# A hybrid decoder layer on eight cores: Q, K and V projected token-major in the feed phase

### Which function is being tuned?

```python
xn = rms_norm(x, norm_g)                                  # x: (1, 2048, 1024)
proj = xn @ w_in                                          # 1024 -> 3328
q, k, v, g_attn, b_gate, c_gate, h_in, g_conv = split(proj, [512,128,128,512,512,512,512,512])
q, k = partial_rope(q, pos), partial_rope(k, pos)         # first 16 of the 64 of each head
attn = sliding_window_sink_attention(q, k, v, sinks)      # window 128, 8 query heads, 2 key/value heads
y_attn = attn * silu(g_attn)
y_conv = b_gate * causal_short_conv(c_gate * h_in, conv_w) * silu(g_conv)    # width 3
h = x + concat([y_attn, y_conv]) @ w_out
out = rms_norm(h, final_g)
```

### What was edited?

- Six items are now worked tile by tile in the feed phase: K, V and the four Q. x comes with its halo. The operands change places: 128 tokens of x are stationary, and the weights of two items (256 columns) or four (512) move. The outputs are token-major: K and V side by side in three banks, one for each 128 tokens (`kv_out`), Q in two (`q_out`). The pieces are 11, the later ones of two tiles of k; the weights of piece 1 are issued by ACT, and the small constants behind piece 3 by SP.
- ACT squares x itself in two halves, DVE folds each half twice (`add_squares`), and six matmuls with one column add them; the halo's own split, squares and reduction and the squares of rows are gone.
- r is multiplied in when ACT copies K, V and Q out (a factor for each token, which is a partition now). DVE rotates the first 16 columns of each head (`rotate`): four operations for K and four for each block of Q, with a table of 16 rows that PE transposes (`turn_ropes`). PE transposes K (3) and Q (8), V no more. The high and low parts are read from PSUM.
- x_own, the rows for the residual sum, comes at slot 28 in two halves, into buffers of Q's rows and of the probabilities. There are 8 raw buffers instead of 6. Five more buffers share memory.
- The items have a new order, ACT splits five slots ahead instead of four, and the slots of all steps are new.

```diff
-ITEMS = [('Q', 0), ('Q', 1), ('Q', 2), ('Q', 3), ('G', 0), ('G', 1), ('K', 0), ('V', 0), ('H', 0), ('C', 0), ('H', 1), ('B', 0), ('C', 1), ...
+ITEMS = [('K', 0), ('V', 0), ('Q', 0), ('Q', 1), ('Q', 2), ('Q', 3), ('G', 0), ('H', 0), ('C', 0), ('G', 1), ('H', 1), ('C', 1), ('G', 2), ...
-FIRST = 4
+FIRST = 6
-RAW = 6
+RAW = 8
-HI_AHEAD = 4
+HI_AHEAD = 5
-K_SPREAD_SLOT = 10
-QK_SLOT = [11, 13, 16, 18]
+K_OUT_SLOT = 5
+Q_OUT_SLOT = [6, 8]
+K_TURN_SLOT = 9
+Q_TURN_SLOT = [8, 11]
+Q_LOW_SLOT = [12, 12]
+QK_SLOT = [13, 14, 16, 19]
 # SP
+                sp.dma_start(x[:, k0:k1], x_t[:, k0:k1]).then_inc(x_piece_in[i], 16)
+                if i != 1:
+                    sp.dma_start(w_raw[:, j0:j1, rows], w_items[j0:j1, :, rows]...).then_inc(w_piece_in[i], 16)
+                if j == ROWS_SLOT:
+                    sp.wait_ge(q_turned, BLOCKS)
+                    sp.dma_start(h[0], x_own[0]).then_inc(x_own_in, 16)
+                    sp.wait_ge(p_turned, UNITS)
+                    sp.dma_start(h[1], x_own[1]).then_inc(x_own_in, 16)
 # POOL
-            pool.tensor_tensor(rope_t[:, :, :], rope_t[:, :, :], r_all..., ALU.mult).then_inc(rope_scaled, 1)
-            pool.tensor_tensor(v_raw, v_raw, r_all[:, :], ALU.mult).then_inc(v_scaled, 1)
 # ACT
+            def square_half(i):
+                act.activation(squares[i]..., x[:, i * KT // 2:(i + 1) * KT // 2], ACT.Square, scale=D_MODEL ** -0.5)
+            def k_out():
+                act.wait_ge(r_done, 1)
+                for b in range(TILES):
+                    act.activation(k_rows[:, b], kv_out[b][:, 0:P], ACT.Copy, scale=r[:, b:b + 1]).then_inc(k_copied, 1)
 # DVE
+            def add_squares(i):
+                dve.tensor_tensor(squares[i][:, 0:2 * W], squares[i][:, 0:2 * W], squares[i][:, 2 * W:], ALU.add)
+                dve.tensor_tensor(square_sums[:, i], squares[i][:, 0:W], squares[i][:, W:2 * W], ALU.add)
+            def rotate(rows, first, heads, b0, b1, copied, steps, done):
+                dve.tensor_tensor(a, src, cos, ALU.mult)
+                dve.tensor_tensor(b[:, :, :, 0:HALF], src[:, :, :, HALF:], sin[:, :, :, 0:HALF], ALU.mult)
+                dve.tensor_tensor(b[:, :, :, HALF:], src[:, :, :, 0:HALF], sin[:, :, :, HALF:], ALU.mult)
+                dve.tensor_tensor(src, a, b, ALU.add)
+            def low_q(b):
+                dve.wait_ge(q_hi, 2 * (b + 1))
+                for e, (src, dst) in enumerate(((lo, hi), (hi, lo))):
+                    ins = dve.tensor_tensor(q_st[dst, e::2, b * P:(b + 1) * P], q[src], q_st[src, e::2, ...], ALU.subtract)
 # PE
-                            for n, (w, v) in enumerate(PASSES):
-                                mm = pe.matmul(bank(j), w_split[:, j, w, k * P:(k + 1) * P],
-                                               (x_hi, x_lo)[v][:, k, HALO:], ...
+                        for b in range(TILES) if j0 == 0 else range(1, TILES):
+                            for n, (v, w) in enumerate(PASSES):
+                                mm = pe.matmul(dst, (x_hi, x_lo)[v][:, k, b * P:(b + 1) * P],
+                                               w_split[:, j0:j1, w, k * P:(k + 1) * P], ...
+                if IN.index(ITEMS[j]) - FIRST == 1:
+                    pe.wait_ge(rope_copied, 1)
+                if IN.index(ITEMS[j]) - FIRST == 2:
+                    pe.wait_ge(k_copied, TILES)
+                    pe.wait_ge(v_lo, TILES)
+            def sums():
+                pe.wait_ge(half_added, 2)
+                for b in range(TILES):
+                    for i in range(2):
+                        mm = pe.matmul(sums_of[:, b:b + 1], square_sums[:, i, b * P:(b + 1) * P], ones[:, :], ...)
```

More of the change, by code:

```diff
@@ L120 @@
 STEPS_ROPE = 4
+ROPE_AFTER = 3
+HALF = ROT_DIM // 2
+ROPES = TILES * 2 * ROT_DIM
 STEPS_CONV = CONV_K
@@ new lines, in q_rows_out, with high_k @@
+            def q_rows_out(b):
+                act.wait_ge(proj_done, FIRST)
+                act.wait_ge(r_done, 1)
+                act.activation(q_rows[:, b], q_out[b], ACT.Copy, scale=r[:, 1 + b:2 + b]).then_inc(q_copied, 1)
+            def high_k():
+                act.wait_ge(k_turned, 1)
+                for half in range(2):
+                    for kv in range(N_KV_HEADS):
+                        to = kv ^ half
+                        ins = act.activation(k_st[to * HEAD_DIM:(to + 1) * HEAD_DIM, 2 * kv],
+                                             k_turned_to[kv * HEAD_DIM:(kv + 1) * HEAD_DIM], ACT.Copy)
+                    ins.then_inc(k_hi, 1)
@@ L1029, in sums @@
             def sums():
-                pe.wait_ge(halo_added, 1)
-                pe.matmul(halo_sums, halo_square_sum[:, :], ones[:, :], start=True, stop=True).then_inc(summed, 1)
+                pe.wait_ge(half_added, 2)
+                for b in range(TILES):
+                    for i in range(2):
+                        mm = pe.matmul(sums_of[:, b:b + 1], square_sums[:, i, b * P:(b + 1) * P], ones[:, :],
+                                       start=i == 0, stop=i == 1)
+                mm.then_inc(summed, 1)
             def spread_r():
@@ L1125, in _ @@
             pe.wait_ge(consts_made, 5)
+            turn_ropes()
             for s in range(FIRST, N - LAST):
```

440 lines of the change are left out of this document (226 added, 214 removed).

### What does the profiler show before the change?

How to read it: one execution, slowest core, us unless ns; L and a number is a source line. 1 busy time by engine, 2 the same in 40 slices (tenths; PEclk the granted TensorE clock), 3 DMA queues, 4 the chain that set the end, 5 groups by cost and what they waited for, 6 DMA issues and landing times.

```text
span 140.5 us, 2732 instructions; the slowest of 8 cores (136.4 to 140.5 us)
## 1 busy us (share of the span) xinstructions
PE 122.0 (87%) x828; PEld 115.3 (82%) x828; DVE 100.8 (72%) x188; ACT 88.7 (63%) x194; POOL 31.0 (22%) x41
## 2 busy tenths in 40 slices
PE   4949998939999876999699999999999999999920
PEld 5939998939899766989699999988989988888810
DVE  1357537750487999999979989959499698951561
ACT  4468346963555990387679699499939955602261
POOL 3000000002510220001002933529866200000530
PEclk9995999986999997799999999999999999999995
DMA  3699899964999430471443545442616640000034
GB/s 102 144 262 313 189 309 220 317 206 142 335 358 361 163 140 0 150 224 78 152 149 106 199 149 152 154 149 63 236 16 219 211 149 13 0 5 0 0 149 149
DMA packets 12623, 22.61 MB, mean 161 GB/s; under 512 B 1472, under 2 KB 7872, under 8 KB 12608
## 3 DMA queue, kind: packets, MB, share of 16 engines
q1 hardware_dynamic: 12464, 22.43, 51.2%
q10 hardware_dynamic: 144, 0.00, 0.1%
HBM read 21.38 MB, written 1.05 MB: 160 GB/s over the span
## 4 chain that ended last, share of the span: by engine, by line
DVE 26%; PE 21%; DMA 17%; issue 15%; SPq 10%; ACT 6%; DVEq 1%; ACTq 1%; POOLq 0%
DMA w_raw<-in_w_items 17%; DVE w_split L699 9%; PE ps_s L1097 8%; PE ps_proj L1024 4%; PE ps_t L1097 4%; SPq L367 4%; SPq L368 3%; ACT probs L570 2%; PE ps_r L1097 2%; PE ps_o L1097 2%; DVE attn L748 2%; DVE x L811 2%; DVE probs L850 1%; ACT w_split L488 1%; DVE attn L743 1%
## 5 line engine op out<-in xcount | busy, mean ns | idle before, releaser
L1024 PE MATMUL ps_proj<-x_hi,w_split 128*128 128x256 f32 (+2 forms) x320 | 66.1, 298 | 5.3 <-DVE w_split L699 3.1
L1024 PEld LDWEIGHTS ps_proj<-x_hi,w_split 128*128 128x128 f32 x320 | 53.3, 196 | 6.7 <-issue 6.6
L1024 PE MATMUL ps_proj<-x_lo,w_split 128*128 128x256 f32 (+2 forms) x160 | 47.1, 294 | 0.0
L699 DVE TENSOR_TENSOR w_split<-w_raw,w_split 128x1024 fp32r<-128x1024 f32 x30 | 38.3, 1281 | 3.3 <-ACT w_split L488 3.0
L488 ACT ACTIVATE w_split<-w_raw 128x1024 fp32r<-128x1024 f32 x30 | 31.5, 1052 | 4.0 <-DMA w_raw<-in_w_items 3.9
L1024 PEld LDWEIGHTS ps_proj<-x_lo,w_split 128*128 128x128 f32 x160 | 31.3, 196 | 0.1
L1005 PE MATMUL ps_proj<-x_hi,w_split 128*128 128x256 f32 x48 | 11.7, 318 | 1.9 <-DVE w_split L712 1.9
L428 POOL TENSOR_TENSOR x<-x,r_all 128x256 f32<-128x256 f32 x4 | 4.7, 1164 | 30.6 <-DVE x L811 30.6
L1005 PEld LDWEIGHTS ps_proj<-x_hi,w_split 128*128 128x128 f32 x48 | 9.5, 225 | 2.1 <-issue 2.1
L1097 PE MATMUL ps_s<-w_split,mix_hi 128*128 128x512 f32 x32 | 9.2, 394 | 0.0
L570 ACT ACTIVATE probs<-probs,neg_max 128x128 f32<-128x128 f32 x16 | 6.2, 391 | 4.0 <-DVE neg_max L862 4.0
(11 more groups left out here) (133 smaller groups left out, 239.4 us busy)
## 6 DMA issues: line engine op xcount, KB each, us to landing
w_raw<-in_w_items SPq DMA_DIRECT2D x30, 512.0 KB, 3.9
w_raw<-in_w_items SPq DMA_DIRECT2D x7, 256.0 KB, 5.3
x<-in_x_t SPq DMA_DIRECT2D x8, 128.0 KB, 5.2
h<-in_x_own SPq DMA_DIRECT2D x1, 1024.0 KB, 9.2
out<-h SPq DMA_DIRECT2D x3, 256.0 KB, 2.1
x<-in_x_t SPq DMA_DIRECT2D x1, 512.0 KB, 10.7
x<-in_g_final SPq DMA_DIRECT2D x1, 512.0 KB, 14.8
rope_t<-in_rope SPq DMA_DIRECT2D x1, 384.0 KB, 10.7
```

The source lines that it names most:

```text
L699: dve.tensor_tensor(w_split[:, j % SPLIT, 1], w_raw[:, j % RAW], w_split[:, j % SPLIT, 0].bitcast(F32), ALU.subtract).then_inc(w_lo, 1)
L1024: mm = pe.matmul(bank(j), w_split[:, j % SPLIT, w, k * P:(k + 1) * P], (x_hi, x_lo)[v][:, k, W - n:], start=k == 0 and i == 0, stop=k == K ...
```

### How fast was the old version?

| | us |
|---|---|
| median of the runs | 142.01 |
| lowest and highest | 141.75 and 142.27 |
| profiled execution, its own time | 142.06 |
| its span (core 5, the slowest) | 140.5 |
| spans of the cores | 136.4 to 140.5 |
| busy: PE, DVE, ACT, POOL | 122.0, 100.8, 88.7, 31.0 |

### What did the forecast say?

It took PE to bound the second half and what feeds PE the first. 28.5 + 95.0 + 3.3 = 126.8 us to the last matmul, + 6.1 = 132.9 us span, with 1.56 around it 134.5 us; range 129 to 141.

### What happened to the run time?

Faster: a run takes 4.3% less time than it did.

The changed kernel takes 136.65 us in the median of its runs, against 142.52 us for the kernel before, run beside it. The ratio is 0.957, 95% interval 0.952 to 0.962: faster. (Medians are over all executions, but one in which the cores of a die ran at a lower clock than the others', or whose time lies over 1.5% above the kernel's fastest, is left out of every ratio and interval.) Its profiled execution took 137.03 us with a span of 135.5 us on core 5, the slowest; the spans of the cores lie between 128.3 and 135.5 us. The seven executions behind the ratio are shorter, 134.8 to 136.4 us, with 133.2 to 134.9 us on their slowest cores; the profile shows a long execution.

A forecast was written before the change was run, and what follows sets the result against it.

The forecast's parts named there:

- feed phase ends: Start of the kernel: 10.0 us for step 0, 17.0 for seven steps, 1.5 for the lower clock, 28.5 us.
- PE's work behind it: From the feed phase to the last matmul: 95.0 us of PE work, bounds 93 and 96.
- waits behind it: PE's waits from the feed phase to the last matmul, lower clock included: 3.3 us, bounds 0.8 and 6.8.
- last matmul to end: Unchanged work at the kernel's end, behind the last matmul: 6.1 us.
- around the span: Time of an execution outside its span, taken from the kernel before: 1.56 us.
- Does DMA keep up?: Feed phase: 4.72 MB, the last piece there at 21.6 us, PE 4 us behind DMA and so the bound.
- The gap before K: PE's 2.51 us wait ahead of K's first matmul, put on SP's queue ahead of the weights, would go.
- a slack of 0.3 us: End of the feed phase: split of item 6 ready at 28.2 us; beyond 0.3 us every delay counts in full.
- The first (DVE's lag survives): Only the feed changes; ACT's PSUM reads delay DVE, 6.8 us of waits stay: 141.5 us, no change; chance 0.14.
- The second (ACT's piece): Feed start: ACT's 256 KB piece shares engines with x and w of k = 0, 1.9 us: 136.4 us; chance 0.07.
- The third, PE low through the feed phase: PE never leaves the lower clock there, seven steps cost 28.6 us: 146.5 us, slower than before; chance 0.07.
- The fourth: Output items: late rows block weights 29 to 33, PE stands once, 2.2 us plus 1.5 for clock: 138.2 us; chance 0.09.

### Why the prediction came out as it did

The forecast was 134.5 us; the profiled execution took 137.03 and the median is 136.65, inside the range. The sum hides errors of opposite sign, and that it comes so near is luck. On core 5, by the prediction's own terms:

| term | forecast | measured | difference |
|---|---|---|---|
| feed phase ends | 28.5 | 35.8 | +7.3 |
| PE's work behind it | 95.0 | 93.1 | -1.9 |
| waits behind it | 3.3 | 0.4 | -2.9 |
| last matmul to end | 6.1 | 6.2 | +0.1 |
| around the span | 1.56 | 1.53 | 0 |
| time | 134.5 | 137.0 | +2.6 |

**The feed phase: the step "Does DMA keep up?" failed.** I compared total bytes with a mean rate, 4.72 MB at 266 GB/s, and found PE 4 us behind. But a phase that is fed piece by piece is late as soon as one piece is, and I had put no gap above 1 us after the first. The third tile starts at 18.34 us; in the forecast two steps were done at 10.0 + 2.43 = 12.4 us. That is 5.9 us of the 7.3: the two steps were done at 13.51 us, 1.1 us late, and the wait of 4.83 us followed. (The first step ended at 10.16 us, as forecast, but not by the way forecast: the granted clock was 1.00 from 6 to 16 us, where the forecast had a lower one, and waits filled the time.) The other 1.4 us is the clock behind the gap: the six steps left took 35.82 - 18.34 = 17.5 us where 6 x 2.43 = 14.6 is PE's own, 2.9 us against the 1.5 charged. PE's granted clock was 0.66 and 0.50, the lower level being 0.5, from 16 to 24 us, after a gap of 4.83 us. The pitch of 2.43 us for a step was right: at full clock the two-tile groups of the chain start 33.14 - 28.24 = 4.90 us apart, 2.45 for a step. In a shorter execution the miss is smaller: if span less feed end is 99.7 us there, too, slowest cores of 133.2 to 134.9 us had a feed phase of 33.5 to 35.2 us (an estimate).

What made the piece late: the prediction spoke of the constants only where they stood in the way of K before, and did not ask what they do in the middle of the new feed phase. Moved behind it, they give back 2.5%. The time of their issue, 2.0 us on cores 3 and 4 and 3.1 us on core 5, is not all of it: on cores 1 and 2 x of the tiles 2 and 3 is issued at 5.4 us, as on core 3, and takes 9.3 to 9.6 us to land instead of 5.6. In the three runs in which SP issues the constants there (the changed kernel, the one with the piece on SP, the one with DVE's work put back) some cores' DMA engines are busy for 0.30 to 0.79 of the time from 8 to 12 us; in the four in which it doesn't, all cores' for 0.89 or more. Why the engines stand idle behind these transfers no run shows.

**The waits behind it: right in cause, too careful in size.** The rotations took 0.20 to 0.29 us, near the 0.25 taken, Q's low parts 0.69 as read from the 128x512 row, and PE idles 0.37 us from 35.8 us to its last matmul. With 6.1 us of DVE's work put back the scores wait 4.1 us; with DVE's rotation cut in the kernel before, their wait for Q goes. Those two runs carry this step. The scores were called "even, a wait of 0 to 2 us", and the 3.3 us took in a lower clock; there was neither.

**The gap before K: right that it goes, wrong why.** I put it on the rows, table and constants in SP's queue. The rows alone are not the cause (0.994, gap unchanged); the order on ACT and DVE is most of it, the halo's squares and their reduction standing ahead of the split of K, both of which the change removed. The transfer of 15.58 us in the earlier trace rows had misled me, and its own numbers speak against it: it starts at 25.64 and ends at 41.22 us, 10.7 us after K's product has begun, so K can't have waited for it. K's weights were there when ACT split them at 27.17 us; what stood ahead of DVE's part of that split was this reduction:

```profile
27.11 1.95 DVE L725 TENSOR_REDUCE halo_square_sum<-attn 128x128 f32<-128x1024 f32 x1 [0.63 <-ACT attn L632]
28.97 1.22 DVE L699 TENSOR_TENSOR w_split<-w_raw,w_split 128x1024 fp32r<-128x1024 f32 x1
```

**Not in the sum at all: eight raw buffers.** I named them in the description and gave them no price. With six, some 4 us come back, as a wait for item 6, to which I had given a slack of 0.3 us, and a lower clock behind it. There was slack only because of them.

**Work on PE.** Six sums of squares take 1.50 us in 12 records and were charged 1.7. Where most of the 1.9 us lies I haven't settled; it is within the bounds of 93 and 96.

**The rivals.** The first (DVE's lag survives) is refuted by the 0.36 us at the scores. The second (ACT's piece): moving the piece doesn't bring the first tile forward, and no gain in time shows. The third, PE low through the feed phase, came true from 16 to 24 us and cost 2.9 us, a quarter of its 28.6 - 17.0 = 11.6. The fourth is refuted: PE idles for 0.01 us from 72 us on, while the rows come in.

### What carries over to other kernels?

A phase fed in pieces is timed by the arrival of each piece, not by bytes over bandwidth: list what is issued ahead of every piece, and put anything small that isn't needed yet behind the last one. Moving it to another engine's queue is not the same, as that engine's own work then stands behind the issue. When a wait is taken away, look for the next one in the same chain, as in the kernel before, where the wait went from K to V to the weights behind to the scores and the time stood still until DVE had less to do. A change with many parts is priced part by part, its buffers included: a constant that only grows a ring of buffers was worth some 4 us here.
